# A decoder step on one core: the samples' compression moved beside the prompt's sparse attention, and one stage for all other sample loads

## The chip, the cores and the metric

One core of a Trainium2 chip. The metric is the time of one execution on the device, in microseconds (us). PE is TensorE, DVE is VectorE, ACT is ScalarE, POOL is GpSimd, SP is SyncE, which here only issues DMAs. PEld is PE's weight load, which has rows of its own.

## What is computed

One inference step of a one-layer decoder for a prompt of 512 tokens and 8 samples of 4 new tokens with 4,096 past tokens each, all in float32. Three branches share the input: sparse attention, dilated attention, a gated MLP. The part that matters here is the samples' sparse attention. Its compressed keys and values come from every page of the past (8 samples, 32 pages of 128 rows):

```
def compress_rows(x, pe, w1, b1, w2):
    b, t, g, dh = x.shape
    nseg = t // CMP_STRIDE
    nc = nseg - CMP_SPAN + 1
    segs = x[:, :nseg * CMP_STRIDE].reshape(b, nseg, CMP_STRIDE, g, dh)
    blocks = jnp.concatenate([segs[:, j:j + nc] for j in range(CMP_SPAN)], axis=2)
    blocks = blocks + pe[:, None, :].astype(x.dtype)
    flat = jnp.moveaxis(blocks, 3, 2).reshape(b, nc, g, CMP_BLOCK * dh)
    return jax.nn.gelu(flat @ w1 + b1) @ w2
```

A block of 32 rows is two segments, so `flat @ w1` is the sum of a first half (segment n) and a second half (segment n + 1). With these keys the queries get the first attention branch and the importance of each 64-row block; the 16 best blocks are the second branch, a window of 512 the third. The kernel scores all 4,096 past keys and masks what is not selected. The dilated branch reads 1,152 keys and values of 8 heads per sample. The prompt has the same three branches over its own 512 tokens, and the caches come back shifted by four rows (new_win, new_dil).

## The kernel before, in words

The program is a row of blocks. Between blocks all engines meet. Inside a block each engine runs its own list in order and waits on semaphores. A float32 matmul stands in the trace as two records, a transpose as one.

1. **Projections** (0 to 201 us): norm, products with streamed weights. `load_units` streams 512 KB units of weights on SP's queue through a ring `wring` of nine.
2. **The prompt's sparse attention** (201 to 438 us): 14 us of bias matmuls (L1052), the prompt's own compression (`hidden_pe`, L716, and `second_pe`), then four turns of a hardware loop. `att_pe`, `att_act` and `att_dve` go through eight blocks a turn (2 heads by 4 tiles of 128 queries; tile i has i + 1 key tiles): scores (L817, L818, L821), mask and maximum on DVE, exp on ACT, scaling on DVE, transposes of the probabilities (L833, L839), copies on ACT, values (L850, L852, L857). Scores run two blocks ahead. SP loads the nine weight units for the block after.
3. **The prompt's dilated attention** (438 to 924 us).
4. **Compression of the samples, with group 0** (924 to 1206 us). Unit u is the keys or values of one sample, 16 units. `load_cmp` (L1565) reads 32 pages of 64 KB for each, 12 on SP's queue, 12 on POOL's, 8 on ACT's. `half_pe` (L1580) does 8 matmuls of 512 columns for each half. ACT and DVE do bias, join, square, tanh, gelu, and `second_unit_pe` (L1595, L1600) projects. Between them stand the other steps of samples 0 to 3, whose loads (`load_quad`, 1 MB each, a ring of four, `NQ`) are asked for by the table `ASKED`.
5. **Group 1 and the dilated samples** (1206 to 1406 us): scores of samples 4 to 7 (`sel_pe`, L1395) alternate with dilated keys of group 0 (`dil_step_pe`, L1806), then softmax, then values (L1497, L1530), then dilated keys of group 1, then dilated values of both groups (L1837).
6. **Merge, output product, FFN** (1406 to 2257 us).

Apart from this, POOL issues the **bulk copies** of the caches (`bulk_copies`, L309), DRAM to DRAM: four in block 1, four in block 2, 24 in block 3. The first eight are (2048 - 4) x 1024 x 4 bytes = 8.37 MB each. Two are in flight at a time:

```
                if sent["n"] and sent["n"] % 2 == 0:
                    eng.wait_ge(sm["bulk_done"], 16 * sent["n"])
```

A quad is one load of the ring. `sel` and `sel_v` quads are 16 pages of 64 KB, eight on SP's queue and eight on POOL's, each with its page number in a register. The others (`win_k`, `win_v`, `dil_k`, `dil_v`) are one DMA with 2 KB rows.

Of the kernel before, what the change touches and what calls it, by code (L numbers as in the profile page):

```python
# [21 lines left out]
P = 128  # L22
# [234 lines left out]
def trunk(nc, t):  # L257

    ctx = ExitStack()
    with ctx:  # L260
# [67 lines left out]

        pc = ExitStack()
# [4 lines left out]
        bias = sb("bias", [HID, 2], pc)  # L334
        p1 = ExitStack()
        p12 = ExitStack()
        wr = sb("wring", [P, RING, UNIT], p12)
# [4 lines left out]
        xT = sb("xT", [P, KD, NT], p1)  # L342
# [7 lines left out]
        uT = sb("uT", [P, 4, NT], p1)  # L350
        vn = sb("vn", [P, NI + 1, 512], p1)
        tmp = sb("tmp", [P, NT], p1)
        tmp2 = sb("tmp2", [P, NT], p1)
# [72 lines left out]
        with nc.Block() as block:  # L426
            @block.sync
            def _(sp):
# [14 lines left out]
                sp.dma_start(half[:, :], t["half"]).then_inc(s_sgl, 16)  # L443
                load_units(sp, wr, RING, U_DIL - RING)
# [30 lines left out]
            @block.gpsimd  # L475
            def _(pool):

                pool.wait_ge(s_sgl, 16 * 8)
                bulk_copies(pool, 4)
# [57 lines left out]
            def _(dve):  # L537
# [46 lines left out]
                dve.wait_ge(s_sgl, 16 * 8)  # L584
                dve.wait_ge(s_std, 1)
                ch.link(dve.reciprocal(var[:, :], var[:, :]))
                for i in range(NI + 1):
# [6 lines left out]
                    if i == 2:  # L594
                        a_tile(1)
                for h in range(8):
# [204 lines left out]
        PBUF = 3  # L801
# [177 lines left out]

        p2 = ExitStack()  # L980
        att_T = [sb(f"att_T{i}", [P, 1280], p2) for i in range(PBUF)]
        att_pT = [sb(f"att_pT{i}", [P, 1280], p2) for i in range(2)]
        att_m = sb("att_m", [P, PBUF, 3], p2)
        att_d = sb("att_d", [P, PBUF, 3], p2)
# [7 lines left out]
        qslot = sb("qslot", [P, SEQ], p2)  # L992
        s_q = sem("q_slot_ready")

        def nsa_widths(i):
            return P * (i + 1), NC_P

        with nc.Block() as block:
            @block.sync
            def _(sp):  # L1000

                load_units(sp, wr, U_DIL, RING)
# [6 lines left out]
            def _(act):  # L1009
                act.sem_inc(s_att, 1)  # L1010
                compress_act(act, nsegp, hidp, sqp, inp, 0)
# [3 lines left out]
                with act.Fori(0, R) as r:  # L1015
                    hold(act, s_att, r + 1)
                    act.activation(qslot[:, :], qaT[:, bass.ds(r, 1), :].rearrange("p o q -> p (o q)"),
                                   ACT.Copy).then_inc(s_q, 1)
                    att_act(act, r, 0, nsa_widths, True,
                            oaT[:, bass.ds(r, 1), 0:SEQ].rearrange("p o q -> p (o q)"))  # L1020

            @block.vector
            def _(dve):
# [13 lines left out]
                compress_dve(dve, ch, nsegp, hidp, sqp, inp, 0)  # L1037
                with dve.Fori(0, R) as r:
                    ch.enter(r, 96)
                    att_dve(dve, ch, r, 0, nsa_widths, True,  # L1040
                            lambda i: (con[:, C_MC + 384 - P * i:C_MC + 512],
                                       con[:, C_MC + 384 - P * i:C_MC + 512],
                                       con[:, C_CMP + 32 * i:C_CMP + 32 * i + NC_P]),
                            gate=lambda g, i: gate_n[:, i, bass.ds(r * 3 + g * 12, 3)])
                ch.leave(R)

            @block.tensor
            def _(pe):
# [5 lines left out]
                last.then_inc(s_bias, 1)  # L1054
                pe.wait_ge(s_cx, 1)
                pe.wait_ge(s_bias2, 1)
                for kv in range(2):
                    hidden_pe(pe, cxp, nsegp, kv, 0)
                second_pe(pe, nsegp, hidp, 0)
                pe.wait_ge(s_ckr, 1)  # L1060
                with pe.Fori(0, R) as r:
                    hold(pe, s_q, r + 1)
                    att_pe(pe, r, 0, (qslot,) * 3, kvT[:, 2, :], kvT[:, 4, :],
# [3 lines left out]
                           lambda g, i, c: vcP[:, g * DH:g * DH + DH], nsa_widths)  # L1067

        p3 = ExitStack()
# [1276 lines left out]
```

## Time and profile before

| | |
|---|---|
| median of three runs | 2266.81 us (2262.54 to 2268.53) |
| the profiled execution | 2258.88 us |
| its span, first to last instruction | 2257.2 us |
| PE busy | 2016.5 us, 89% |
| PEld busy | 1455.8 us, 64% |
| DVE, ACT, POOL busy | 479.1, 338.1, 278.5 us |
| mean granted clock of PE | 0.90 of 2.4 GHz |
| moved by DMA | 308.67 MB, 137 GB/s over the span |

How to read it: the share of PE is an average over stages with different limits, so the view by stretches is read first. In its rows the columns are the stretch (us from the start), its length, the busy us of PE, PEld, DVE, ACT and POOL with the number of instructions, the granted clock of PE (0.50 is 1.2 GHz, 1.00 is 2.4 GHz), the share of the 16 DMA engines, and GB/s. In a timeline a row is a group of records of one line: start, length from the first record's start to the last one's end, engine, line, operation, operands, number of records. Rows of one engine overlap a little, since the end of a matmul lies after the start of the next. In the DMA view q1 is SP's queue, q0 is POOL's, q10 is ACT's; a row has the records, the MB and the share of 16 engines. Not all matmul records are in a trace.

### The profile page before, as it was taken

How to read it: one execution, taken by the hardware profiler on the slowest of the kernel's cores; microseconds unless marked ns; L12 is line 12 of the kernel's file. 1: busy time of each engine (PE TensorE's matmuls, PEld its weight loads, DVE VectorE, ACT ScalarE, POOL GpSimd, SP SyncE). 2: the span in 40 equal slices, each digit the busy share in tenths (PEclk: the TensorE clock that was granted, in tenths of full speed). 3: DMA queues.
4: the chain of work that ended last, by engine and by line, in shares of the span. 5: the costliest groups of instructions: out<-in, count | busy, mean ns of one | idle time of the engine just before them, and what ended most of it. 6: DMA issues, size and time to landing. Idle time of an engine off the chain costs nothing. (4 is left out here: it accounts for less than half of the span.)

```text
span 2257.2 us, 27140 instructions
## 1 busy us (share of the span) xinstructions
PE 2016.5 (89%) x9306; PEld 1455.8 (64%) x9306; DVE 479.1 (21%) x1227; ACT 338.1 (15%) x850; POOL 278.5 (12%) x508
## 2 busy tenths in 40 slices
PE   6999888898989999699996455999999899999997
PEld 3787655676868676344452121877777688878886
DVE  3401556414050403111412300001110200100001
ACT  3200344303030212111221200000001000000000
POOL 0000000001000000476564630000000000000000
PEclk9995777897979898799997666999999999999999
DMA  9964940284211100577576797422210222212211
GB/s 337 359 233 174 356 167 0 78 313 165 74 39 56 57 0 30 149 224 195 161 221 195 220 319 287 155 75 74 65 56 23 99 66 74 74 65 75 72 49 39
DMA packets 146426, 308.67 MB, mean 137 GB/s; under 512 B 22757, under 2 KB 97832, under 8 KB 143786
## 3 DMA queue, kind: packets, MB, share of 16 engines
q1 hardware_dynamic: 105002, 152.89, 20.4%
q0 software_dynamic: 22912, 146.41, 19.2%
q10 hardware_dynamic: 18432, 8.40, 1.4%
q8 instruction: 40, 0.66, 0.1%
q14 instruction: 40, 0.33, 0.0%
HBM read 296.89 MB, written 102.57 MB: 177 GB/s over the span
## 5 line engine op out<-in xcount | busy, mean ns | idle before, releaser
L1580 PE MATMUL bank<-cx,w 128*128 128x512 f32 x512 | 229.4, 602 | 17.0 <-DMA cx<-in_cmp_pages 17.0
L419 PE MATMUL bank<-hT,wring 128*128 128x272 f32 (+1 forms) x816 | 195.8, 393 | 4.4 <-ACT obT L912 2.7
L422 PE MATMUL bank<-hT,wring 128*128 128x272 f32 (+1 forms) x816 | 195.3, 392 | 0.0
L1580 PEld LDWEIGHTS bank<-cx,w 128*128 128x128 f32 x512 | 96.0, 192 | 136.3 <-issue 136.3
L419 PEld LDWEIGHTS bank<-hT,wring 128*128 128x128 f32 (+1 forms) x816 | 153.2, 188 | 39.2 <-issue 6.5
L422 PEld LDWEIGHTS bank<-hT,wring 128*128 128x128 f32 (+1 forms) x816 | 153.6, 188 | 33.4
L2240 PE MATMUL bank<-aT,wring 128*128 128x272 f32 x512 | 159.2, 393 | 1.7 <-DVE aT L2196 1.7
L2244 PE MATMUL bank<-aT,wring 128*128 128x272 f32 x512 | 159.1, 392 | 0.0
L1565 POOL DMA_DIRECT2D cx<-in_cmp_pages x192 | 104.6, 545 | 439.1 <-issue 430.1
L1341 POOL DMA_DIRECT2D ring<-in_sel_pages x256 | 138.9, 543 | 73.0 <-issue 55.4
L2223 PE MATMUL bank<-hT,wring 128*128 128x272 f32 x512 | 125.0, 398 | 10.7 <-DVE hT L410 10.7
L2226 PE MATMUL bank<-hT,wring 128*128 128x272 f32 x512 | 122.6, 392 | 0.0
L2223 PEld LDWEIGHTS bank<-hT,wring 128*128 128x128 f32 x512 | 98.7, 193 | 31.9 <-issue 11.1
L2240 PEld LDWEIGHTS bank<-aT,wring 128*128 128x128 f32 x512 | 97.2, 190 | 22.1 <-issue 2.1
L2244 PEld LDWEIGHTS bank<-aT,wring 128*128 128x128 f32 x512 | 97.3, 190 | 20.1
L2226 PEld LDWEIGHTS bank<-hT,wring 128*128 128x128 f32 x512 | 97.3, 190 | 20.1
L2099 PE MATMUL bank<-hT,wring 128*128 128x272 f32 x384 | 94.0, 398 | 9.5 <-DVE gm L2064 5.3
L833 PE MATMUL bank<-con,att_T 128*128 128x128 f32 x320 | 69.1, 366 | 33.1 <-issue 26.8
L2102 PE MATMUL bank<-hT,wring 128*128 128x272 f32 x384 | 91.9, 392 | 0.0
L2099 PEld LDWEIGHTS bank<-hT,wring 128*128 128x128 f32 x384 | 73.7, 193 | 26.2 <-issue 6.6
L2102 PEld LDWEIGHTS bank<-hT,wring 128*128 128x128 f32 x384 | 73.0, 190 | 15.0
L833 PEld LDWEIGHTS bank<-con,att_T 128*128 128x128 f32 x320 | 48.6, 186 | 48.9 <-issue 48.1
(294 smaller groups left out, 2211.6 us busy)
## 6 DMA issues: line engine op xcount, KB each, us to landing
wring<-in_w SPq DMA_DIRECT2D x163, 512.0 KB, 3.5
out_new_dil<-in_cache_dil POOLq DMA_DIRECT2D x8, 8176.0 KB, 42.9
ring<-in_sel_pages SPq DMA_DIRECT2D x256, 64.0 KB, 2.7
ring<-in_sel_pages POOLq DMA_DIRECT2D x256, 64.0 KB, 2.5
out_new_dil<-in_cache_dil POOLq DMA_DIRECT2D x8, 2032.0 KB, 12.5
ring<-in_dil_k POOLq DMA_DIRECT2D x14, 1024.0 KB, 7.5
cx<-in_cmp_pages SPq DMA_DIRECT2D x192, 64.0 KB, 3.1
cx<-in_cmp_pages POOLq DMA_DIRECT2D x192, 64.0 KB, 3.5
```

Of the source, the lines that this page charges most:

```text
L419: pe.matmul(banks[n % 2][0:m, 0:HT], w[:, k * P:k * P + m], hT[:, k, 0:HT], start=(k == 0), stop=(k == KD - 1))
L422: last = pe.matmul(banks[2 + n % 2][0:m, 0:HT], w[:, k * P:k * P + m], hT[:, k, HT:NT], start=(k == 0), stop=(k == KD - 1))
L833: last = pe.transpose(banks[bank][:, kt * P:kt * P + P], T[:, off + kt * P:off + kt * P + P], ident)
L1341: eng.dma_start(slot[:, j, P * i:P * i + P], t["sel_pages"][bass.ds(page, 1), :, P * kv:P * kv + P].rearrange("o p n -> (o p) n")).then_in ...
L1565: eng.dma_start(cxh[kv][:, CMP_FROM[who] + i, :, :, :].rearrange("p g j s -> p (g j s)"), t["cmp_pages"][bass.ds(page, 1), :, P * kv:P * k ...
L1580: last = pe.matmul(banks[hf][:, :].rearrange("p (g a s) -> p g a s", g=G, s=8), w1[:, kv, 8 * hf + jj, :], cxh[kv][:, :, :, jj, :].rearran ...
L2099: pe.matmul(banks[n % 2][:, 0:HT], w[:, k * P:k * P + P], hT[:, k, 0:HT], start=(k == 0), stop=(k == KD - 1))
L2102: last = pe.matmul(banks[2 if n % 2 == 0 else 7][:, 0:HT], w[:, k * P:k * P + P], hT[:, k, HT:NT], start=(k == 0), stop=(k == KD - 1))
L2223: pe.matmul(banks[n % 2][:, 0:HT], w[:, k * P:k * P + P], hT[:, k, 0:HT], start=(k == 0), stop=(k == KD - 1))
L2226: last = pe.matmul(banks[2 + n % 2][:, 0:HT], w[:, k * P:k * P + P], hT[:, k, HT:NT], start=(k == 0), stop=(k == KD - 1))
L2240: mm = pe.matmul(banks[3 + n][:, 0:HT], w[:, k * P:k * P + P], aT[:, kk, 0:HT], start=(kk == 0), stop=(kk == 31))
L2244: last = pe.matmul(banks[5 + n][:, 0:HT], w[:, k * P:k * P + P], aT[:, kk, HT:NT], start=(kk == 0), stop=(kk == 31))
```

## The change

Block 4 is gone. Its compression moves into block 2, all else of the samples into one block after block 3.

**Block 2** is written out (32 iterations in place of four turns of eight), and `qslot` is not needed. The compression of a sample is four chunks of eight pages: SP alone loads them, 128 KB a page with rows of 1 KB, three chunks in flight, into the space of `wring`, which is idle until block 3. A chunk is four parts of eight matmuls with 128 columns (keys and values, first and second half). Chunks 0 to 3 stand before the first scores, chunk n + 4 in four parts between the steps of block n. Scores run one block ahead. The nine weight units for block 3 are loaded after the last chunk is summed.

```
+        def load_chunk(sp, c):
+            b, q = c // 4, c % 4
+            if c >= 3:
+                sp.wait_ge(s_x, c - 2)
+            for i, page in enumerate(page_numbers(mybir.EngineType.SP, b * PAGES + 8 * q, 8)):
+                sp.dma_start(cxb[c % 3][:, 256 * i:256 * i + 256],
+                             t["cmp_pages"][bass.ds(page, 1), :, :].rearrange("o p n -> (o p) n")
+                             ).then_inc(s_xl[c % 3], 16)
+
+        def chunk_pe(pe, c, part):
+            kv, hf = part // 2, part % 2
+            if part == 0:
+                pe.wait_ge(s_xl[c % 3], 128 * (c // 3 + 1))
+                if c >= 2:
+                    pe.wait_ge(s_xa, c - 1)
...
+            for jj in range(JJ):
+                last = pe.matmul(
+                    banks[5 + c % 2][:, P * part:P * part + P].rearrange(
+                        "p (g a s) -> p g a s", g=G, s=8),
+                    w1[:, kv, 8 * hf + jj, :],
+                    x[:, :, kv, :, jj, :].rearrange("p a g s -> p g a s"),
+                    start=(jj == 0), stop=(jj == JJ - 1))
...
             @block.sync
             def _(sp):
-
+                for c in range(CHUNKS):
+                    load_chunk(sp, c)
+                sp.wait_ge(s_x, CHUNKS)
                 load_units(sp, wr, U_DIL, RING)
...
+                hidden_pe(pe, cxp, nsegp, 0, 0)
+                chunk(0)
+                hidden_pe(pe, cxp, nsegp, 1, 0)
+                chunk(1)
+                chunk(2)
                 second_pe(pe, nsegp, hidp, 0)
+                chunk(3)
                 pe.wait_ge(s_ckr, 1)
...
+                scores_pe(pe, 0)
+                for n in range(NBLOCKS):
+                    c = n + AHEAD
+                    more = c < CHUNKS
+                    if n + 1 < NBLOCKS:
+                        scores_pe(pe, n + 1)
+                    if more:
+                        chunk_pe(pe, c, 0)
+                    flip_long_pe(pe, n)
+                    if more:
+                        chunk_pe(pe, c, 1)
+                    flip_short_pe(pe, n)
+                    if more:
+                        chunk_pe(pe, c, 2)
+                    values_block_pe(pe, n)
+                    if n % 4 == 3:
+                        project_pe(pe, n // 4, min(n + 2, NBLOCKS))
+                    if more:
+                        chunk_pe(pe, c, 3)
```

ACT and DVE get the chunk's bias and join (`chunk_act`, `chunk_dve`, three chunks ahead of the block), and in two blocks of four the gelu of a sample's keys or values (`square_act`, `inner_unit_dve`, `tanh_unit_act`, `outer_unit_dve`); `project_act` copies the compressed keys and values to `kc` and `vc`, which now live until the sample block. POOL's bulk copies stay where they are.

**The sample block** scores both groups, then does the values of both. Each group has its own buffers (`T`, `TD`, `score`, `mt`, `dn`), so that a group's softmax does not hold the next one's scores. The order of the loads:

```
         for gg in range(2):
             QUADS += [("win_k", gg, 0)]
             for c in range(9):
-                QUADS += [("dil_k", 0, c)] if gg else []
+                QUADS += [("dil_k", gg, c)]
                 QUADS += [("sel", gg, c)] if c < 8 else []
-            QUADS += [("sel_v", gg, c) for c in range(8)] + [("win_v", gg, 0)]
-        QUADS += [("dil_k", 1, n) for n in range(9)]
-        QUADS += [("dil_v", gg, n) for gg in range(2) for n in range(9)]
+        for gg in range(2):
+            for c in range(9):
+                QUADS += [("sel_v", gg, c) if c < 8 else ("win_v", gg, 0), ("dil_v", gg, c)]
...
-            return (1, 0) if n % 2 == 0 else (0, 1)
+            return (1, 0) if n % 4 < 2 else (0, 1)
```

The ring stays at four quads. The page table is loaded and clamped in block 1.

How the instructions move, at three places. SP's queue at the start of block 2, before (L320 are the weight units):

```order
L426 UNCONDITIONAL_BRANCH [waits gate_rows_landed]
L999 UNCONDITIONAL_BRANCH [waits barrier_Pool_Activation_PE_DVE_SP_release]
L320 DMA wring<-in_w 128x1024 [waits w_used] x9
L998 UNCONDITIONAL_BRANCH
L1089 UNCONDITIONAL_BRANCH [waits barrier_Pool_Activation_PE_DVE_SP_release]
```

and after (the first page reads of chunk 0, each with its page number):

```order
L447 UNCONDITIONAL_BRANCH [waits gate_rows_landed]
L1238 UNCONDITIONAL_BRANCH [waits barrier_Pool_Activation_PE_DVE_SP_release]
L333 TENSOR_LOAD pt
L1035 ISA
L1035 DMA wring<-in_cmp_pages 128x256
L1035 ISA
L1035 DMA wring<-in_cmp_pages 128x256
```

The nine units now stand behind the 256 page reads. PE at the start of block 2 after the change, from the bias (L1326) through the chunks (L1047) to the first scores (L1140):

```order
L1326 MATMUL bank<-pe_t,w 128x1 x32
L739 MATMUL bank<-cxp,w 128x64 x16
L1047 MATMUL bank<-wring,w 128x128 x32
L739 MATMUL bank<-cxp,w 128x64 x16
L1047 MATMUL bank<-wring,w 128x128 x64
L751 MATMUL bank<-hidp,w 64x31 x2
L756 MATMUL bank<-w,hidp 31x64 x2
L1047 MATMUL bank<-wring,w 128x128 x32
L1140 MATMUL bank<-kvT,qaT 128x128
L1141 MATMUL bank<-kvT,qaT 128x128
L1144 MATMUL bank<-kcP,qaT 128x31
```

Four chunks are in front of the first scores. PE in one later iteration, block n with four key tiles, after the change:

```order
L1140 MATMUL bank<-kvT,qaT 128x128
L1141 MATMUL bank<-kvT,qaT 128x128
L1144 MATMUL bank<-kcP,qaT 128x31
L1047 MATMUL bank<-wring,w 128x128 x8
L1154 MATMUL bank<-con,att 128x128 x8
L1047 MATMUL bank<-wring,w 128x128 x8
L1161 MATMUL bank<-con,att 31x128
L1047 MATMUL bank<-wring,w 128x128 x8
L1173 MATMUL bank<-att,v_nat 64x128 x8
L1176 MATMUL bank<-att,vcP 64x128
```

These are the scores of block n + 1, the transposes and values of block n, and three of the four parts of a chunk between them; before, L1580 had its matmuls of 128x512 in a block of their own.


## Rows read from the trace of the kernel before

**Rows 1.** Busy time by stretches, three stages
```profile
201.00:438.00 237.00, 200.21 (x906) 147.44 (x907) 123.46 (x497) 87.17 (x304) 2.85 (x6) 0.70 0.46 162
...
924.00:1206.00 282.00, 263.20 (x1059) 119.69 (x1059) 51.98 (x84) 51.38 (x99) 179.56 (x331) 0.96 0.71 202
1206.00:1406.00 200.00, 106.24 (x1031) 40.85 (x1031) 32.80 (x63) 21.49 (x41) 81.89 (x141) 0.65 0.77 264
```

**Rows 2.** The same view, two stretches of small matmuls
```profile
201.00:215.00 14.00, 13.78 (x64) 13.69 (x64) 3.11 (x9) 0.00 (x0) 1.23 (x2) 0.50 1.04 384
225.00:230.00 5.00, 4.99 (x24) 4.80 (x23) 0.00 (x0) 0.00 (x0) 0.00 (x0) 0.50 0.93 312
```

**Rows 3.** DMA queues, 210 to 250 us, then 256 to 261 us
```profile
q0 software_dynamic: 216, 13.08, 95.5%
q1 hardware_dynamic: 217, 0.82, 6.7%
...
q1 hardware_dynamic: 502, 1.82, 94.5%
```

**Rows 4.** By stretches, after the copies and in the dilated keys' loads
```profile
310.00:315.00 5.00, 4.74 (x29) 3.46 (x28) 2.44 (x11) 2.08 (x10) 0.00 (x0) 0.98 0.09 39
1325.00:1352.00 27.00, 15.21 (x208) 4.65 (x211) 4.07 (x8) 2.85 (x7) 3.74 (x5) 0.73 1.02 382
```

**Rows 5.** Timeline of PE (start, us, what), compression block
```profile
1013.66 7.13 PE L1580 MATMUL bank<-cx,w 128*128 128x512 f32 x16
1020.63 1.00 PE L1600 MATMUL bank<-w,hid 128*128 128x64 f32 x8
1021.46 7.08 PE L1580 MATMUL bank<-cx,w 128*128 128x512 f32 x16
...
1068.06 0.65 PE L1595 MATMUL bank<-hid,w 128*64 128x255 f32 x4
```

**Rows 6.** Timeline of PE, prompt's sparse attention at full clock
```profile
257.29 1.10 PE L833 MATMUL bank<-con,att_T 128*128 128x128 f32 x8
...
263.22 1.09 PE L850 MATMUL bank<-att_pT,v_nat 128*64 128x128 f32 x8
264.14 1.04 PE L852 MATMUL bank<-att_pT,v_nat 128*64 128x128 f32 x8
265.11 0.43 PE L857 MATMUL bank<-att_pT,vcP 31*64 31x128 f32 x2
...
267.52 0.66 PE L833 MATMUL bank<-con,att_T 128*128 128x128 f32 x4
268.43 0.30 PE L839 MATMUL bank<-con,att_T 128*31 128x128 f32 x1 [0.26 <-ACT att_pT L899]
268.65 0.43 PE L850 MATMUL bank<-att_pT,v_nat 128*64 128x128 f32 x2
...
269.24 0.43 PE L857 MATMUL bank<-att_pT,vcP 31*64 31x128 f32 x2
...
284.05 0.49 PE L817 MATMUL bank<-kvT,qslot 64*128 64x128 f32 x2 [1.59 <-ACT qslot L1017]
...
284.74 0.68 PE L817 MATMUL bank<-kvT,qslot 64*128 64x256 f32 x2
```

**Rows 7.** Timeline of PE, the prompt's own compression at 1.2 GHz
```profile
215.18 4.08 PE L716 MATMUL bank<-cxp,w 128*128 128x64 f32 x18 [0.40 <-DVEq L1036]
```

**Rows 8.** Timeline of SP's queue, page reads of the compression
```profile
926.23 13.59 SPq L1565 DMA_DIRECT2D cx<-in_cmp_pages  x24
```

**Rows 9.** Timeline of PE, sample loads in pairs, and the end of that block
```profile
1229.08 1.94 PE L1395 MATMUL bank<-ring,qb 128*32 128x512 f32 x8 [2.29 <-DMA ring<-in_sel_pages]
...
1250.23 1.94 PE L1395 MATMUL bank<-ring,qb 128*32 128x512 f32 x8 [0.96 <-DMA ring<-in_sel_pages]
...
1400.53 1.93 PE L1837 MATMUL bank<-dvn,pTD 12*32 12x512 f32 x8
...
1409.37 3.09 PE L2099 MATMUL bank<-hT,wring 128*128 128x272 f32 x6 [4.20 <-DMA wring<-in_w]
```

More of the change, by code:

```diff
@@ new lines, in chunk_act @@
+        def chunk_act(act, c):
+            b, q = c // 4, c % 4
+            act.wait_ge(s_x, c + 1)
+            if q == 0 and b >= 2:
+                act.wait_ge(s_h2, b - 1)
+            for kv in range(2):
+                last = act.activation(
+                    hid[:, b % 2, kv, :, 64 * q:64 * q + 64],
+                    banks[5 + c % 2][:, 256 * kv:256 * kv + P].rearrange("p (g s) -> p g s", g=G),
+                    ACT.Identity, bias=bias[:, kv:kv + 1])
+            last.then_inc(s_xe, 1)
@@ new lines, in values_block_pe @@
+        def values_block_pe(pe, n):
+            r, hh, r0, i, w = place(n)
+            if n % NBLK == 0:
+                pe.wait_ge(s_att, r + 1)
+            pe.wait_ge(s_ptc, 3 * n + 3)
+            pT = att_pT[n % 2]
+            o = banks[4][r0:r0 + DH, i * P:i * P + P]
+            for kv in range(2):
+                for kt in range(i + 1):
+                    pe.matmul(o, v_nat[:, kv, kt, r0:r0 + DH],
+                              pT[:, 512 * kv + kt * P:512 * kv + kt * P + P],
+                              start=(kv == 0 and kt == 0), stop=False)
+            pe.matmul(o, vcP[:, r0:r0 + DH], pT[0:NC_P, 1024:1024 + P], start=False,
+                      stop=True).then_inc(s_pv, 1)
@@ L1195, in trunk @@
         p3.close()
[L1196 to L1204 removed]
+        pR.close()
         GB = 4
@@ new lines, in values_pe @@
+        def values_pe(pe, gg, k):
+            at = 10 * gg + k
+            pe.wait_ge(s_fc, at + 1)
+            if k == 0:
+                pe.wait_ge(s_wr, 2)
+                if gg:
+                    pe.wait_ge(s_om, gg)
+            if k < 9:
+                n = QAT[("sel_v", gg, k) if k < 8 else ("win_v", gg, 0)]
+                quad_landed(pe, n)
+            else:
+                pe.wait_ge(s_vn, 32)
+            for i, (c0, m) in enumerate(turns_of(k)):
+                for j in range(GB):
+                    b = GB * gg + j
+                    if k < 9:
+                        v = ring[:, n % NQ, j, P * i:P * i + P]
+                    else:
+                        v = (vc[:, b, 0, :], vc[0:m, b, 1, :], vnew[:, b, :])[i]
+                    last = pe.matmul(banks[7][NS * j:NS * j + NS, 0:P],
+                                     pT[0:m, at % 3, P * i + NS * j:P * i + NS * j + NS], v,
+                                     start=(k == 0 and i == 0), stop=(k == 9 and i == 2))
+            last.then_inc(s_e, 1)
```

1035 lines of the change are left out of this document (515 added, 520 removed).

## Prediction

> **What bounds the kernel now.** I read the stages first [rows 1]. TensorE (PE) is the long engine in all but one of them. The block of the prompt's sparse attention takes 237 us, of which PE is busy 200, at a mean granted clock of 0.70: PE works there, but half of the time at 1.2 GHz. The compression block takes 282 us with PE busy 263 at clock 0.96, so it is bound by matmuls. The next block, the second group of samples and all dilated samples, takes 200 us with PE busy 106 and the DMA engines at 0.77: it is bound by loads and by the softmaxes between them. The projections before 201 us, the prompt's dilated attention (438 to 924) and everything after 1406 us are not touched. So the change exchanges 237 + 282 + 200 = 719 us for two blocks, and the question is what these two take.
>
> The granted clock comes second [rows 2]. PE stood at 0.50 (1.2 GHz) while it ran without a gap on one-column matmuls (201 to 215 us) and on those with 64 columns per weight load (225 to 230 us). In the compression block, with 512 columns per load, it was at full speed but for a few us.
>
> Third, the queues. Between 210 and 250 us the bulk cache copies, two in flight, moved 216 records of 61 KB, and SP's queue in the same time 217 records of 3.8 KB [rows 3]: **one record of each in turn**. 216 records over 16 DMA engines in 40 us make a turn of 2.96 us. SP's queue so gets 5.4 records per us, whatever is in them. Between the two pairs of copies (256 to 261 us) SP's queue alone moved 1.82 MB in 5 us. Two copies are 16.7 MB; at 13.08 MB in 40 us that is 51 us a pair: 205 to 256, and 262 to 310, where the DMA share falls to 0.09 [rows 4].
>
> **The change, part by part.**
>
> (1) Matmuls of the compression. Before: 256 matmuls of 512 columns, each two records; 16 records take from 1013.66 to 1020.63, 0.44 us each [rows 5], so 223 us. After: 32 chunks of 32 matmuls with 128 columns, 2,048 records. No row has 128 weight columns with 128 moving ones. With 64 moving columns a record is 0.104 us at full clock (1020.63 to 1021.46, 8 records, [rows 5]); with 64 weight columns and 128 moving it is 0.118 (16 records from 263.22 to 265.11, [rows 6]). I take 0.118: a chunk is 64 x 0.118 = 7.6 us, 242 in all. The bounds are 0.104 (6.7 us) and, at 1.2 GHz, twice 0.118 (15.1 us).
>
> Whether the load of 128 weight columns lies beside the multiply is to be seen at 1.2 GHz: 64 records with one moving column take 13.78 us, 0.215 each [rows 2], and 18 records with 64 columns 4.08, the last one's 0.42 apart 0.215 each [rows 7]. The 64 columns cost nothing, so they overlap. The Trainium skill, "TensorE: Matmul & The Clock Gate", Part 3 ("What overlaps and what doesn't"), says that a weight load overlaps a running matmul only when their row groups differ; by it a record would be the load and the multiply in sequence, an estimate of 0.21 us at full clock, and the sum 190 us higher. Those two rows do not agree with it.
>
> (2) The attention beside it. At full clock a block with four key tiles costs 4.30 us of values and scores (263.22 to 267.52), 1.10 for eight transposes (257.29) and 0.22 for the short one (268.43 to 268.65); with one tile 0.95 for values (268.65 to 0.36 after 269.24), 0.69 for scores (284.05 to 284.74), and 0.5 for two transposes and the short one [rows 6]. Over one to four tiles, linear between 2.1 and 5.6, the mean is 3.9 us a block. An iteration with a chunk is 3.9 + 7.6 = 11.5, with the quarter-microsecond waits that the trace has 11.7 us. DVE has 123 us and ACT 87 us in this block [rows 1], for 32 blocks of attention 3.9 and 2.7 us each; the compression adds at most what they had in its own block, 52 and 51 us, 1.6 us a chunk. Both fit beneath PE, and the flips of block n use probabilities that were begun an iteration earlier. Project_pe adds 0.83 + 0.65 us for each sample [rows 5].
>
> (3) **The chunks' loads.** The nine weight units that SP asked for at this block's start had a cover of 237 us. Now 24 page reads take their place, SP issues one in 0.57 us (13.59 us for 24, [rows 8]), and each row of 1 KB is a record. About four pages slip in before the copies fill the engines at 205. Of chunk 0, some 600 of 1,024 rows are left; 50 us x 5.4 bring 270. The rest, chunk 1 and nearly half of chunk 2 come in the 6 us of the gap at about 0.3 MB/us (a bit under the 0.36 of [rows 3], for rows of a quarter the size). Then 48 us x 5.4 = 260 rows more, and chunk 2 lands at about 312. In PE's order chunks 2 and 3 stand ahead of the first scores: chunk 2 from 312 at the low clock (11 us), second_pe 2, chunk 3 at 8, small waits 2: **attention starts at 335**. Without the wait it would be 201 + 14 (bias) + 7 + 7 (hidden_pe at the low clock) + 12 + 7 + 7 + 8 (chunks) = 263. The stall is 72 us. What hides it: nothing, all engines of the block wait in the same order.
>
> From 335: 5 to fill, 28 x 11.7 = 328, 7 x 1.5 = 10, the last four blocks without chunks, bound by their chain, 24, last projection and copy 3. End at 705. The weight units of the next block, asked for when the last chunk is summed, have 24 us of cover; alone 4.7 MB need 13. The block takes 504 us: **+267**.
>
> (4) One stage for all other samples. 72 loads of 1 MB through a ring of four. Four sel loads and three dil_k loads alternating take from 1229.08 to 1250.23, 7.05 us a pair [rows 9]; 32 pairs are 224. Loads of wide rows alone ran at 382 GB/s [rows 4], 2.74 us each, eight are 22. PE needs 1.94 us for each load even at the low clock (the row at 1229.08), 3.9 of the 7. Group 0's softmax lies beside group 1's keys, group 1's beside group 0's values. Head 4, turn from keys to values 3, tail 9 (1400.53 to 1409.37, [rows 9]). Together 262 for 482: **-220**. POOL loses 192 page issues, ACT 128; neither was waited for.
>
> Sum: +47 on a span of 2257.2, 2304; the execution was 2258.9, so 2306. The median shown (2266.81) is 8 above it: 2314.
>
> **Rivals.**
>
> (a) The copies do not starve the pages: the engines share by bytes, so a chunk needs 1.05 MB at half of 327 GB/s, 6.4 us, less than its matmuls. For it: only rows of 4 KB were seen beside the copies. Against it: 217 to 216. No stall, 2314 - 72 = 2242, faster. It decides if attention starts before about 285 us. Chance 0.14.
>
> (b) Several 1 KB rows go in one turn. Eight per engine (a whole page) would be 128 KB in 2.96 us, 24 us a chunk: chunks 0 to 3 are in by 262, attention begins near 277, then waits for chunks 4 and 5 until 311; iteration 2 starts near 324 and not at 335 + 5 + 23 = 363: 39 us less, 2275. The Trainium skill, "DMA: Bandwidth & Descriptors", Queues, rings and completion order, has engines change rings only after a packet of 9 to 17 descriptors. The trace counts one for one, but a packet of small rows is not in it. Chance 0.08.
>
> (c) The mixed block runs at half the assumed rate. Its clock may stay at 1.2 GHz, since 128 columns a load are nearer to the 64 of [rows 2] than to 512: then 22 us per iteration, 28 x 10.5 = 290 more, about 2600. Or load and multiply add up in a way that 64 columns do not show: 190 more, about 2500. Against the first: a 128-column multiply is as long as its load, so the array moves nearly all the time; against the second, [rows 2, 7]. Chance 0.07 for both, 0.05 and 0.02.
>
> (d) The stream does not hold 7 us a pair: after each wait SP and POOL have eight pages each to issue one by one, and the ring gives only two pairs of lead. At 8 us, +32: 2346. The same time would result from iterations of 12.8 us. Chance 0.11.
>
> **How the numbers follow.** The forecast has 0.60, about 2314; its own range is 2275 to 2360 (iterations 11.2 to 13, stall 55 to 75, stream 250 to 275). The 8-in-10 range takes in (a), (b) and (d): 2236 to 2375; (c) is outside. A measurement of this kernel can tell 0.3%, 7 us. Faster: (a) and the low tail of the rest, 0.22. Within: 0.08. Slower: 0.70.
>
> **What would show it.** Right: the first scores near 335 us, with PE waiting for cmp_pages twice, before chunk 0 and before chunk 2; then about 11.7 us per iteration at a clock above 0.95; the dilated attention again 486; the sample stage about 262 at a DMA share near 0.9. Wrong: first scores near 263 (a) or 277 (b); long stretches at 0.50 after 335 (c); pairs over 7.5 us (d).

## The result and the profile after

| | before | after |
|---|---|---|
| median of four runs | 2265.40 us (2262.54 to 2268.53) | 2301.29 us (2298.80 to 2307.33) |
| the profiled execution, its span | 2258.88, 2257.2 us | 2301.66, 2300.0 us |

The ratio is 1.0162 (95% interval 1.0137 to 1.0187): 36 us slower. The forecast was 2314 us, with a range of 2236 to 2375 and a chance of 0.70 for slower.

Where it went, first by stretches of the changed kernel [rows 1 have those of before]:

```profile
0.00:210.20 210.20, 182.25 (x728) 126.52 (x729) 54.74 (x119) 37.32 (x73) 2.44 (x8) 0.91 0.71 254
210.20:345.40 135.20, 58.94 (x392) 58.24 (x392) 5.96 (x20) 3.74 (x14) 2.05 (x4) 0.61 0.88 295
345.40:671.50 326.10, 324.94 (x2556) 293.07 (x2554) 138.91 (x491) 105.55 (x366) 0.00 (x0) 1.00 0.28 85
671.50:708.40 36.90, 25.20 (x103) 16.84 (x102) 15.27 (x50) 12.72 (x40) 0.11 (x1) 0.68 0.33 129
708.40:1199.00 490.60, 459.80 (x2064) 355.98 (x2064) 131.79 (x320) 89.09 (x200) 11.76 (x24) 0.89 0.26 93
1199.00:1450.00 251.00, 142.15 (x1482) 58.55 (x1482) 50.80 (x96) 36.75 (x68) 156.99 (x276) 0.69 0.91 305
1450.00:2300.00 850.00, 813.89 (x3520) 671.63 (x3520) 84.69 (x146) 51.91 (x133) 0.00 (x0) 0.98 0.20 72
```

| stage | before | forecast | after |
|---|---|---|---|
| projections | 201 | 201 | 210 |
| block 2, until the first scores | | 134 | 135 |
| the 28 iterations with a chunk, and the start before them | | 343 | 326 |
| the last blocks | | 27 | 37 |
| block 2 | 237 | 504 | 498 |
| prompt's dilated attention | 486 | 486 | 491 |
| samples | 482 | 262 | 251 |
| rest | 851 | 851 | 850 |
| span | 2257 | 2304 | 2300 |

The reader sees three things in the rows. From 210.2 to 345.4 PE is busy 59 of 135 us while the DMA engines are at 0.88: PE waits for data, and the engines move something else. From 345.4 to 671.5 PE is busy 325 of 326 us at clock 1.00: the mixed block is bound by PE alone. In the sample stage (1199 to 1450) PE is busy 142 of 251 us and the DMA engines are at 0.91: bound by loads.

The first stretch in the timeline of PE (start, length, line, operands, records; in brackets the idle time before and what ended it):

```profile
267.18 9.46 PE L1047 MATMUL bank<-wring,w 128*128 128x128 f32 x64 [35.73 <-DMA wring<-in_cmp_pages]
276.47 3.68 PE L739 MATMUL bank<-cxp,w 128*128 128x64 f32 x32
320.28 17.32 PE L1047 MATMUL bank<-wring,w 128*128 128x128 f32 x128 [40.12 <-DMA wring<-in_cmp_pages]
...
338.11 7.41 PE L1047 MATMUL bank<-wring,w 128*128 128x128 f32 x64
345.45 0.48 PE L1140 MATMUL bank<-kvT,qaT 64*128 64x128 f32 x2
```

PE waits 35.7 us before chunk 0 and 40.1 us before chunk 1: the 128 records after the second wait are chunks 1 and 2, one behind the other, and the 64 at 338.11 are chunk 3. The scores (L1140) start 135 us after the block's start. The DMA queues of the changed kernel in 210 to 215 us, then in 270 to 300 us, q0 being the bulk copies and q1 the pages:

```profile
q1 hardware_dynamic: 5, 0.01, 0.3%
...
q0 software_dynamic: 168, 9.94, 96.0%
q1 hardware_dynamic: 169, 0.16, 2.2%
```

No page comes in ahead of the copies: five records of q1 in the block's first 5 us. Later it is 168 records of 59 KB and 169 of 1 KB in 30 us. Between the two pairs of copies, 260 to 267 us:

```profile
q1 hardware_dynamic: 1523, 1.38, 64.7%
q0 software_dynamic: 25, 0.59, 23.6%
```

Here q1 moved 1.38 MB in 7 us. In the 30 us of the rows above it moved 0.16 MB. Added up, q1 has 5 records in 210 to 215 us, 242 in 215 to 260 and 1,680 in 260 to 268, 1,927 in all. Chunks 0 and 1 are 2,048 rows of 1 KB: the gap between the pairs brought chunk 0 but did not complete chunk 1, whose last rows then took turns with the records of the second pair; the wait ended at 320.

One iteration at full speed, in the timeline of PE: a block with four key tiles, three of the chunk's parts (L1047) around its transposes and values, and the projection of a sample (L1107, L1112):

```profile
381.71 2.05 PE L1047 MATMUL bank<-wring,w 128*128 128x128 f32 x16
383.60 1.04 PE L1154 MATMUL bank<-con,att 128*128 128x128 f32 x8
384.47 1.95 PE L1047 MATMUL bank<-wring,w 128*128 128x128 f32 x16
386.26 0.27 PE L1161 MATMUL bank<-con,att 128*31 128x128 f32 x1
386.37 1.95 PE L1047 MATMUL bank<-wring,w 128*128 128x128 f32 x16
388.25 1.96 PE L1173 MATMUL bank<-att,v_nat 128*64 128x128 f32 x16
...
390.50 0.65 PE L1107 MATMUL bank<-hid,w 128*64 128x255 f32 x4
391.08 1.10 PE L1112 MATMUL bank<-w,hid 128*128 128x64 f32 x8
```

Sixteen records take 1.79 to 1.89 us until the next row starts, 0.112 to 0.118 us each. A whole chunk (338.11 to 345.45) is 7.34 us.

### The profile page after: what moved, and what is told of

Same layout as the page of the kernel before. It is cut to its first block and busy times, and to the rows that moved or that the text cites. A ratio compares the mean times of both kernels' runs of the same rounds, so it can differ in the third digit from the quotient of the medians.

```text
span 2300.0 us, 28805 instructions
## 1 busy us (share of the span) xinstructions
PE 2007.2 (87%) x10842; PEld 1580.8 (69%) x10842; DVE 482.2 (21%) x1241; ACT 337.1 (15%) x894; POOL 173.3 (8%) x312
## 5 line engine op out<-in xcount | busy, mean ns | idle before, releaser
L1047 PE MATMUL bank<-wring,w 128*128 128x128 f32 x2048 | 256.4, 281 | 75.9 <-DMA wring<-in_cmp_pages 75.9
L1047 PEld LDWEIGHTS bank<-wring,w 128*128 128x128 f32 x2048 | 242.3, 195 | 81.0 <-DMA wring<-in_cmp_pages 76.2
L440 PE MATMUL bank<-hT,wring 128*128 128x272 f32 (+1 forms) x816 | 200.5, 400 | 11.6 <-DMA wring<-in_w 6.8
L443 PE MATMUL bank<-hT,wring 128*128 128x272 f32 (+1 forms) x816 | 195.3, 392 | 0.0
L1434 DVE COPY dq<-bank 128x240 f32<-128x240 f32 x36 | 14.7, 408 | 289.6 <-PE bank L443 289.6
L309 POOL DMA_DIRECT2D out_new_dil<-in_cache_dil x24 | 12.1, 509 | 780.4 <-POOLq L1237 442.6
L2300 DVE TENSOR_TENSOR aT<-rl 128x544 f32 x32 | 23.2, 726 | 216.6 <-ACT rl L2285 216.6
```

The source lines that it names most:

```text
L440: pe.matmul(banks[n % 2][0:m, 0:HT], w[:, k * P:k * P + m], hT[:, k, 0:HT], start=(k == 0), stop=(k == KD - 1))
L443: last = pe.matmul(banks[2 + n % 2][0:m, 0:HT], w[:, k * P:k * P + m], hT[:, k, HT:NT], start=(k == 0), stop=(k == KD - 1))
L1047: last = pe.matmul(banks[5 + c % 2][:, P * part:P * part + P].rearrange("p (g a s) -> p g a s", g=G, s=8), w1[:, kv, 8 * hf + jj, :], x[:, ...
L2300: dve.tensor_tensor(aT[:, bass.ds(j * 8 + n, 1), :].rearrange("p o q -> p (o q)"), rl[:, n % 2, :], rl[:, n % 2, :], ALU.mult).then_inc(s_ ...
```

## The experiments

**1. The changed kernel without the copies in block 2.** The four copies are issued at the head of block 3.

```diff
             @block.gpsimd
             def _(pool):
-                bulk_copies(pool, 4)
+                pass
```

> The changed kernel, with the four cache copies of the prompt's sparse block issued after the block instead, at the head of the 20 (so far) of the dilated block; nothing is left out. Theory (the copies' 61 KB records and the page rows take turns one for one, and 72 us of the block are a stall on that): PE no longer waits for cmp_pages for more than a few us, the first scores of the attention come at 270 to 285 us instead of 345.5, and the dilated block hides the copies, since its weight units are asked for a turn of 122 us ahead: 2301 - 60 to 75 = 2226 to 2241 us, faster than before. Rival 1 (the chunks are late by themselves, by the reads of 1 KB rows or by the 0.57 us that SP needs to issue each): still two waits of PE on cmp_pages of some 30 us, 2290 to 2300. Rival 2 (the starvation moves on with the copies: nine weight units of 128 records at 5.4 per us need 24 us each while the copies last, 102 us): the first scores early as in the theory, but PE waits for w in the dilated block, and the time is 2270 to 2300.

Measured: 2218.24 us (2210.21 to 2223.45), ratio to before 0.9773 (0.9733 to 0.9814). So the stall was the copies', and the gain is larger than the theory's line (2226 to 2241). By stretches of this run:

```profile
201.00:258.00 57.00, 55.88 (x393) 55.48 (x394) 5.91 (x20) 3.75 (x14) 0.00 (x0) 0.77 0.38 112
...
305.00:585.00 280.00, 280.00 (x2206) 252.86 (x2205) 116.81 (x408) 90.56 (x313) 0.00 (x0) 1.00 0.28 84
...
622.60:1114.00 491.40, 459.86 (x2064) 356.01 (x2064) 132.12 (x322) 89.11 (x200) 14.13 (x28) 0.89 0.46 161
1114.00:1368.00 254.00, 144.82 (x1482) 60.53 (x1482) 50.45 (x95) 36.94 (x68) 157.13 (x276) 0.66 0.90 300
```

The first scores come at 257.8, 56 us after the block's start and not 135: 79 us less. No wait for cmp_pages is left. The copies cost nothing visible in block 3 (491 us, as in the changed kernel) at a DMA share of 0.46. Both rivals fall. This version beats the kernel before by 2.3%, and the changed one, at 2301 and (next experiment) 2298 us, by some 80 us. Chunks 1 and 2, which took 17.3 us behind the second wait, take 14.5 here: some 3 of the 79 us are PE at the low clock after its waits.

**2. The changed kernel once more.**

> The changed kernel as it is, once more beside the others. Its projections' block took 210 us and had a wait of 5.5 us for a weight unit, where the two runs with the same code of this block, but without copies in the sparse block, took 201 us. Theory (the wait is chance: which turns the units get beside the copies): 2295 to 2307 us, and the block ends anywhere from 201 to 210. Rival (something of the program, such as where its tensors or its code lie, makes the block 9 us longer): 210 again.

Measured: 2297.72 us, ratio to before 1.0154 (1.0128 to 1.0180), span 2290.0. Two stretches of this run, the projections and block 2 until the first scores:

```profile
0.00:200.70 200.70, 179.88 (x729) 125.09 (x729) 54.76 (x119) 37.31 (x73) 2.43 (x8) 0.92 0.75 266
200.70:335.30 134.60, 58.67 (x392) 57.92 (x392) 5.93 (x20) 3.73 (x14) 2.05 (x4) 0.61 0.88 296
```

Here the projections end at 200.7 and the scores start at 335.3, where the prediction had 201 and 335. Of the profiles with the same code of this block, the changed kernel's first and three of the experiments' ended it at 206 to 210 us, with a wait of 2 to 6 us for a weight unit, and seven at 200 to 202 us. So the 9 us of the profile after are no part of the change. What decides between the two was not isolated.

**3. The same four copies moved in the kernel before.**

> The kernel before, with the same four copies issued in the dilated block; nothing is left out. Theory (the nine weight units asked for in the sparse block had a cover of 237 us, so the copies cost nothing there, and nothing in the dilated block either): 2265 within 5 us, the sparse block 237 us as before. Rival (the copies cost before as well, so that what the first run gains is no cost of the change): 20 us or more faster.

Measured: 2260.07 us, ratio 0.9990 (0.9959 to 1.0021). Before the change the copies had a cover, and the block of the prompt's sparse attention still takes 237 us and the dilated one 486; what experiment 1 gained is what the change had made of them. With the copies in block 3 on both sides, the merging alone is worth 2260 - 2218 = 42 us.

**4. All copies in block 3.** As experiment 1, and the four of the projections' block are issued there too.

> As the run before it, and the four copies of the projections' block are issued in the dilated block too (all 28 there); nothing is left out. Theory: the projections' weight units wait for the same turns (one wait of 15.5 us in the changed kernel, 6.9 before, and the block takes 210 us with PE busy 182), so this block becomes 10 to 20 us shorter; the dilated block has some 205 + 110 us of copies then, of which each turn of 122 us needs nine units: 4 or 5 come in the copies' time and the rest behind them, with the second reload late by at most 10 us. Together 2210 to 2230. Rival (the block of projections waits for its norm and for tensors that come by other ways, not for starved units): 2225 to 2240, the same as the run before. Rival 2 (the dilated block's reloads starve): 2240 to 2300, with PE's waits for w in it.

Measured: 2249.78 us (2246.35 to 2252.86), ratio 0.9912 (0.9884 to 0.9940): 31 us worse than experiment 1. The projections' block gained nothing (201.5 us), so the first rival was right there: it does not wait for starved units for long. The loss is one wait in block 3. Its timeline, PE, then DVE, then SP's queue:

```profile
747.18 3.93 PE L440 MATMUL bank<-hT,wring 128*128 128x272 f32 x16 [0.92 <-ACT obT L933]
...
793.22 6.78 PE L440 MATMUL bank<-hT,wring 128*128 128x272 f32 x16 [31.11 <-ACT dq L1420]
```
```profile
792.51 0.41 DVE L1433 COPY dq<-bank 128x240 f32<-128x240 f32 x1 [55.80 <-DMA out_new_dil<-newd]
```
```profile
633.24 59.04 SPq L1388 DMA_DIRECT2D wring<-in_w  x9
...
696.93 5.18 SPq L1400 DMA_DIRECT2D out_new_dil<-newd  x6
```

PE waits for ACT's copy to dq, and ACT and DVE wait for the stores of the turn before (out_new_dil), which were issued from 697 on, on SP's queue behind nine weight units, and had landed only by 792. I had named the wrong late transfer: the weight units had a turn's lead, the stores of newd had none to spare beside the copies.

**5. Copies kept away from the stores.** Experiment 1, with this in block 3:

```diff
-                bulk_copies(pool, len(bulk) - sent["n"])
+                bulk_copies(pool, 2)
+                pool.wait_ge(s_dout, 2 * OUTS_PER_TURN)
+                bulk_copies(pool, 8)
+                pool.wait_ge(s_dout, 3 * OUTS_PER_TURN)
+                bulk_copies(pool, len(bulk) - sent["n"])
```

> The run without copies in the sparse block (2218 us), with the dilated block's copies kept away from its own stores: one pair first, then ten... of the rest eight after the first turn's stores have landed, the others after the second turn's; nothing is left out. Theory (the 31 us that the run with all copies late lost were one wait of the dilated block on its stores, which had to take turns with 61 KB records; with four copies fewer what is left of it is at most 7 us, 492 against 485 us of block): 2211 to 2218, no wait of DVE and ACT on the stores. Rival (the 7 us are the clock or the scatter of runs): 2216 to 2221, the same. Rival 2 (the copies now run into the third turn's stores): slower than 2222.

Measured: 2217.47 us (2215.43 to 2225.51), ratio 0.9789 (0.9767 to 0.9811). No difference to experiment 1. There DVE waited once for a store of newd, 18.0 us, with no wait of PE behind it; here this wait is gone, and block 3 takes 491 us as before. With four copies less than in experiment 4, the stores have slack enough.

**6. Shorter records.** First the rows of a copy were written as w - S rows of 4 KB:

> The changed kernel, with the four copies of the sparse block in rows of 4 KB instead of sixteen rows that go as records of 61 KB; nothing is left out. Theory (one record each in turn): a turn of a 4 KB and a 1 KB record is some 5 KB per engine, at 0.327 MB/us 64 turns per us, so a chunk needs 16 us beside the copies instead of 190: the first scores at 275 to 300, then some waits on chunks until the copies end near 340; 2235 to 2265 us, and the queue table shows as many records of q1 as of q0 while both have work. Rival (the queues are served by time or by bytes, or the copies come first whatever their records): no change, 2290 to 2305. Rival 2 (4,096 records a pair cost POOL or the queue more than 61 KB ones): copies last over 200 us, and the chunks go on waiting.

Measured: 2298.49 us, ratio 1.0148 (1.0101 to 1.0196), and the queue table showed 170 records of 59 KB and 171 of 1 KB in 270 to 300 us, as before the edit. Rows that lie one behind the other had been joined again, so this told nothing on the theory. Then even and odd rows:

```diff
+                        dst[b, 0:w - S, :].rearrange("(w t) c -> t w c", t=2),
+                        src[b, S:w, :].rearrange("(w t) c -> t w c", t=2),
```

> The changed kernel, with the four copies of the sparse block as even rows and odd rows of 4 KB, which can't be joined to longer records (the run with rows of 4 KB that lie one behind the other left records of 61 KB, and told nothing); nothing is left out. Theory (one record each in turn, so the length of the other queue's records sets what the pages get): a chunk's 1,024 rows come in some 16 us beside the copies, not 190. First scores at 265 to 300 us instead of 345, 2230 to 2265. Rival (bytes, time or a fixed order decide, not records): the chunks are as late as before, 2295 to 2310. Rival 2 (POOL or its queue is slow with 2,044 records a copy): the copies last longer than 105 us, with chunks on time.

Measured: 2551.99 us, ratio 1.1258 (1.1227 to 1.1290). The time lies outside all three lines; of what they say, rival 2 came true (longer copies), and with it the theory's first scores at 265 to 300. Timeline of PE, then the queues in 224 to 254 us:

```profile
254.15 9.24 PE L1054 MATMUL bank<-wring,w 128*128 128x128 f32 x64 [5.71 <-DMA wring<-in_cmp_pages]
263.32 0.48 PE L1147 MATMUL bank<-kvT,qaT 64*128 64x128 f32 x2
...
268.08 3.67 PE L1054 MATMUL bank<-wring,w 128*128 128x128 f32 x16 [1.97 <-DMA wring<-in_cmp_pages]
...
282.02 3.60 PE L1054 MATMUL bank<-wring,w 128*128 128x128 f32 x16 [1.81 <-DMA wring<-in_cmp_pages]
...
295.96 2.05 PE L1054 MATMUL bank<-wring,w 128*128 128x128 f32 x16 [0.81 <-DMA wring<-in_cmp_pages]
...
955.93 6.50 PE L447 MATMUL bank<-hT,wring 128*128 128x272 f32 x16 [279.05 <-PEq L1244]
```

```profile
q1 hardware_dynamic: 2844, 2.58, 29.5%
q0 software_dynamic: 310, 1.27, 10.3%
```

The scores start at 263.3 with a copy under way, so it is not copies as such that held the pages back. But two things changed: the copy's records are of 4 KB and not 59, and it is on few of the engines. The copies now went one behind the other and took 165 to 206 us each; POOL had issued the last of them at 790 and was done with it at 955, and PE stood 279 us at the block's end (the last row of the timeline; PEq is PE's sequencer, here at the end of the block). q0 has 10.3% of 16 engines, 1.6 of them, so a copy ran on about two engines. The Trainium skill, "DMA: Bandwidth & Descriptors", "Why a DMA increments its semaphore by 16 and not by 1", says that the slowest dimension of an access pattern sets how many engines a transfer is spread over; mine was the 2 of even and odd, and the trace agrees. The period of the waits speaks for the length of the records: 310 records in 30 us on two engines are 5.2 per us and engine. If a chunk's 1,024 rows lie evenly on 16 engines, 64 on each, those on the two engines need an estimated 12.4 us in turn with 4 KB records (in turn with 59 KB records, 2.86 us each, it would be 183), and PE waits for a chunk once in 13.94 us (254.15, 268.08, 282.02, 295.96). A run with short records on all 16 engines, which would separate the two, was not made.

**7. Less work in the chunks.** Experiment 1 with every second matmul of a chunk left out (`range(0, JJ, 2)`), then with one of eight left. The compression's sums lack these terms.

> The run without copies in the sparse block (2218 us), with every second matmul of each chunk left out (16 of 32), so that the compression sums half of what it should. Theory (an iteration is the sum of PE's work for the attention block, 3.9 us, and for the chunk, 7.6 us): each chunk gives back 32 x 0.118 = 3.8 us, 28 iterations and four chunks ahead together 121 us: iterations of 7.8 us, 2090 to 2105. Rival (the attention's own chain of DVE and ACT sets a good part of the iteration, and the chunk fills its gaps): less than 90 us given back, iterations over 9 us, with PE idle on att. Rival 2 (at this load PE's clock falls to 1.2 GHz): iterations above 10 us at a granted clock near 0.5.

> As the run before it, with one of eight matmuls of each chunk part left (4 of 32). Theory: below about 6.4 us, which a block took in the kernel before (51.1 us for eight), the chain through DVE and ACT sets the iteration, so this gives 28 x 4.6 to 5.2 for the iterations and 4 x 6.6 for the first chunks, 155 to 172 us less than 2218: 2046 to 2063, with PE waiting for att in each iteration. Rival (PE's sum sets it here too, 3.9 + 0.9 us): 32 x 6.6 = 211 less, 2007. Rival 2 (the chunks' loads, 4.6 us of issues each, or the low clock set it): iterations of 7.5 us and more, 2070 to 2100.

Measured: 2128.78 us with half (ratio 0.9393, 0.9374 to 0.9412), between theory and rival, and 2153.10 us with an eighth (0.9500, 0.9481 to 0.9519), outside all lines. **An eighth of the work takes longer than half of it.** From the first scores to those of the last block, by stretches: all, half, an eighth:

```profile
257.80:602.40 344.60, 338.09 (x2592) 302.06 (x2592) 148.17 (x524) 111.77 (x388) 0.00 (x0) 0.98 0.30 94
```

```profile
252.30:520.30 268.00, 238.43 (x1696) 200.40 (x1696) 147.38 (x524) 112.04 (x388) 0.00 (x0) 0.97 0.41 124
```

```profile
236.60:536.20 299.60, 239.75 (x1025) 176.77 (x1025) 148.17 (x525) 113.92 (x388) 0.00 (x0) 0.67 0.37 114
```

All: 11.1 us a block, PE idle 6.5 of 345 us, clock 0.98. Half: 8.6 us a block and not 7.8, since PE is idle 30 of 268 us, waiting for ACT's copies (L1200) before the values: the attention's chain begins to show, and 89 us came back of 121. With an eighth: 9.7 us a block, PE idle 60 of 300 us, clock 0.67. An iteration did not come down to the 6.4 us that I took from the kernel before. The same eight matmuls of values, in the timeline of PE with half and with an eighth:

```profile
410.17 1.09 PE L1173 MATMUL bank<-att,v_nat 128*64 128x128 f32 x8 [0.93 <-ACT att L1200]
```

```profile
411.78 1.97 PE L1173 MATMUL bank<-att,v_nat 128*64 128x128 f32 x8 [1.71 <-ACT att L1200]
```

1.09 us against 1.97: with an eighth, PE ran at 1.2 GHz for much of the time. Its busy time is the same, 240 against 238 us, with 1,025 records in place of 1,696. So the chunks pay a part of their own cost: they fill PE's gaps, and in these runs it stayed near full speed with 16 or 32 matmuls a chunk and not with four.

**8. What bounds the sample stage.** Three edits of experiment 1, all with the same bytes but from another tensor, so that the pages' keys and values are left out. Reads of 32 partitions with 2 KB rows, eight issues a queue:

> The run without copies in the sparse block (2218 us), and in the sample stage each of the four page reads of 128 rows of 512 B per sample is a read of 32 rows of 2 KB of another tensor, of the same bytes; the pages' values are left out so. The issues stay, one for one. Theory (the stream is bound by the DMA engines, and its 7 us a pair come from 512 B rows: loads of wide rows alone ran at 382 GB/s): with SP and POOL still issuing eight reads each per load, 5.4 us, a pair takes 5.5 to 6.3 us instead of about 6.9, the stage 20 to 45 us less, 2175 to 2200. Rival (the stream is bound by the issues and the waits on the ring, term (d)): 2210 to 2222. Rival 2 (by PE or the softmaxes): no change either, and PE's idle time before the loads does not shrink.

One read per sample, 128 rows of 2 KB, two issues a queue:

> The run without copies in the sparse block (2218 us), and in the sample stage the four page reads of a sample (128 rows of 512 B each) are one read of 128 rows of 2 KB of another tensor, the same bytes with a quarter of the records and of the issues; the pages' keys and values are left out so. (The run with reads of 32 rows was slower, 2255 us: more bytes per record did not help where a read went to 32 partitions.) Theory (the pair's 6.9 us are 512 B records and their issue): a pair comes down to 5.5 to 6 us, the stage 28 to 45 us shorter, 2173 to 2190. Rival (the engines take the same time for the same bytes with rows of 2 KB): 2210 to 2222.

Rows of 512 B, four issues a queue, no page numbers:

> The run without copies in the sparse block (2218 us), and in the sample stage the eight page reads per queue and load are four reads of 256 rows of 512 B of another tensor, with no page number to fetch: the same bytes in the same rows, half of the issues; the pages' keys and values are left out so. With rows of 2 KB and two issues it was 2177 us. Theory (the rows of 512 B cost, the issues do not): 2210 to 2222, pairs of 6.9 us at about 306 GB/s. Rival (the issues, with the fetching of page numbers, set the pair): 2177 to 2190, at about 370 GB/s.

Measured: 2255.37 us (ratio 0.9955, 0.9924 to 0.9985), 2177.27 us (0.9598, 0.9579 to 0.9617), 2194.52 us (0.9698, 0.9656 to 0.9740); experiment 1 had 2218. The stretch from 1200 to 1240 us in experiment 1 and in the three, in this order:

```profile
1200.00:1240.00 40.00, 20.07 (x100) 2.94 (x96) 0.00 (x0) 3.58 (x6) 29.31 (x54) 0.59 0.95 310
```

```profile
1200.00:1240.00 40.00, 17.43 (x84) 2.38 (x76) 8.70 (x15) 9.11 (x12) 25.12 (x46) 0.59 0.98 267
```

```profile
1200.00:1240.00 40.00, 25.59 (x238) 10.16 (x242) 16.81 (x18) 12.36 (x20) 9.61 (x17) 0.75 1.01 384
```

```profile
1200.00:1240.00 40.00, 25.99 (x198) 7.62 (x190) 10.74 (x7) 6.53 (x13) 23.63 (x34) 0.72 1.02 360
```

With the engines busy at 0.95 to 1.02 they moved 310, 267, 384 and 360 GB/s; in all four every second load is one of wide rows to 128 partitions, so these are rates of the mixed stream. From the sample stage's first matmul to the next block's, the four profiles have 257, 293, 214 and 232 us. 24 of the 41 us between 2218 and 2177 (25 of 43 by the profiles) go with the halved issues and the page numbers that are not fetched. The other 17 go with rows of 2 KB in place of 512 B together with a second halving of the issues, from four to two a queue; which of the two gave them was not separated. Neither theory alone: expected for the third edit were 2210 to 2222 by rows, 2177 to 2190 by issues. That the reads to 32 partitions are the slowest, with the widest rows, I had not expected, and whether it is the 32 partitions or that the same rows are read again and again stays open.

## Why the prediction was right

The direction, the size (+47 forecast on the span, +43 and +33 in the two profiled executions after) and the main mechanism hold: the pages starve beside the copies, and the stall takes more than the merging gains. That the sum came so near has some luck in it: the stages are off by -17 and +10 us (2), -11 (4) and +5 (the dilated block), which partly cancel. By its steps:

- **(1) The matmuls.** 0.118 us a record were assumed, 0.116 measured (64 records in 7.41 us); a record with 128 weight columns takes as long as one with 64. The Trainium skill's sentence in "TensorE: Matmul & The Clock Gate", Part 3, "What overlaps and what doesn't" would, by the estimate of 0.21 us a record that the prediction drew from it, make a chunk of 64 records 13.4 us long; the trace, at 7.4 us, does not agree with it here either.
- **(2) The iteration.** With projections 11.7 + 10 / 28 = 12.1 us were forecast; from block 1's scores (346.98) to block 29's (671.53) it is 11.59. That is 14 of the 17 us that this part came out shorter: PE is idle 1.2 of 326 us where a quarter of a microsecond of waits per iteration was assumed, and a chunk takes 7.4 us and not 7.6. The last blocks without chunks gave 10 of them back, 37 us for 27: there PE is at clock 0.68 and waits up to 3.2 us for ACT.

```profile
671.53 0.70 PE L1140 MATMUL bank<-kvT,qaT 64*128 64x256 f32 x2
...
696.23 2.82 PE L1173 MATMUL bank<-att,v_nat 128*64 128x128 f32 x12 [3.21 <-ACT att L1200]
...
708.42 0.82 PE L440 MATMUL bank<-hT,wring 128*128 128x272 f32 x1 [2.09 <-PEq L1237]
```

- **(3) The stall.** Forecast were 72 us and first scores 134 us after the block's start; measured are 79 us, by taking the copies away, and 135 us in two executions. The term was small by 7 us since without the copies the scores start 56 us after the block's begin and not 62. In experiment 1 chunk 0 takes 9.3 us where I had 12, and the second hidden_pe 3.7 where I had 7, since I had both at the low clock, and PE was at full speed from within chunk 0. "One record of each in turn" holds for 1 KB rows: 169 to 168. The account of the chunks beside it was wrong. I let four pages in before the copies (none came), and let the gap bring some 1.8 MB (1.38 in 7 us), with chunk 1 complete and chunk 2 awaited. In both executions PE waited before chunk 1. The first scores came where I had them all the same, because the second wait ends about when the second pair of copies does, at 110 us after the block's start (forecast 111), and because chunks 1 and 2 together took 17.3 us behind it where I had 11 for chunk 2 alone, while second_pe, the small waits and chunk 3 took 8 and not 12. To that extent the 134 are luck. Rivals (a) and (b) needed first scores before 285 and near 277; neither came. For (b) the Trainium skill, "DMA: Bandwidth & Descriptors", Queues, rings and completion order, has typically 9 to 17 descriptors of one ring in a turn; the trace after counts one record, as the trace before did for 4 KB.
- **(4) The samples' stage.** 262 forecast, 251 measured, at the DMA share that the text named (0.91). The mis-sized term is the pair of loads, 7.05 us: in the timeline of PE seven pairs of keys take 46.7 us (1212.39 to 1259.09), 6.7 us each. From the first of these loads to the last one of values (1442.42) it is 230 us for 31 pairs and seven wide loads more; less 19 for the wide ones and 3 for the turn, as forecast, that is 6.7 us a pair again, and 32 times the 0.35 between are the 11 us.

```profile
1212.39 1.93 PE L1738 MATMUL bank<-ring,qb 128*32 128x512 f32 x8 [2.23 <-DMA ring<-in_sel_pages]
...
1259.09 1.93 PE L1738 MATMUL bank<-ring,qb 128*32 128x512 f32 x8 [4.51 <-DMA ring<-in_sel_pages]
...
1442.42 1.06 PE L1935 MATMUL bank<-ring,pTD 128*32 128x512 f32 x8 [0.47 <-DMA ring<-in_dil_v]
```

  Rival (d), 8 us a pair, went the other way; experiment 8 shows that issues do count: halving them, with the page numbers gone and another tensor read, is worth 24 us.
- **(c)** The clock was the open risk, and it stayed at 1.00 for 326 us. Experiment 7 shows that the other side exists: with 16 matmuls a chunk in place of 32 the same stretch still has 0.97, with 4 it falls to 0.67.
- The weight units, the dilated block and the rest were forecast as untouched; the dilated block is 5 us longer (491 against 486, in experiments 1 and 2 too), a cost that the text did not have and that no run isolated.

So the +36 us are not the price of the merging but of the copies beside it (experiments 1 and 3). The two new blocks take 498 + 251 = 749 us for 719 before; in experiment 1 they take 421 + 254 = 675.

## What to carry to other kernels

Before a load with small rows is moved, look at what shares its DMA engines there: here engines that were busy with records of 59 KB gave a queue of 1 KB rows 1/60 of the bytes, and a transfer that had 237 us of cover may get none. Bulk copies belong where the loads beside them are asked for long ahead, and where no small store has to land within a turn. And when work is merged beside a chain that leaves PE gaps, count what the fuller engine gives back in clock: the cost of the added work can be less than its own sum.

## What the runs showed of the hardware

- Two queues side by side moved as many records each, whatever their length: 168 and 169 with 59 KB against 1 KB over 30 us (changed kernel), 216 and 217 with 61 KB against 3.8 KB over 40 us (kernel before). 168 records on 16 engines in 30 us are 2.86 us a turn.
- A copy written as two interleaved halves kept 1.6 of 16 engines busy and took 165 to 206 us, where two joined ones took 54 us together.
- PE at an eighth of the chunk's matmuls had a mean granted clock of 0.67 over 300 us, and the same 32 blocks took 32 us more than with half of them, at 0.97.
- Where every second load of the sample stream had 2 KB rows to 32 partitions, 267 GB/s were moved at a DMA share of 0.98; with 2 KB rows to 128 partitions 384 GB/s (1.01), with 512 B rows to 128 partitions and four issues a queue 360 (1.02), with eight paged issues 310 (0.95).
